# Read-out by direction, gate products of the merge moved into it, projection's first products moved into the merge, routing lists in two steps

## What was changed

The read-out's groups of four tiles are now all of one direction, direction 1 first; the load of direction 0 is the first in the queue. The order on TensorE, ScalarE and VectorE is written out anew. Both gate sums of the merge's tile 0 are made inside the read-out (`ahead`), in the two PSUM banks of the means. The merge leaves them out, makes its last modulation row inside its last "rp" products, and begins the first of the projection's sums with 3 of 8 products in the same banks (`AHEAD`). The routing makes the token list by itself, ahead of the slot list and the gates; the experts' first transposed tile is copied half by ScalarE, half by VectorE.

Read-out, queue and TensorE:

```diff
+def read_out(nc, g, I, ry, py, merged, pb, w_first, w_loaded, later, sums, next_loads, last_loads):
...
+        sqs = [later[:, 0:4 * SEQ].rearrange("p (q n) -> p q n", q=4), merged[:, 4:8, :]]
+        rs = later[:, 4 * SEQ:6 * SEQ].rearrange("p (v n) -> p v n", v=2)
+        GROUPS = [[(d, 4 * i + q) for q in range(4)] for d in (1, 0) for i in range(KT // 4)]
...
+        means = [sums[:, k * SEQ:k * SEQ + SEQ] for k in range(2)]
...
-                box(0)
                 sp.dma_start(y0[:, :, :, :].rearrange("p c k t -> p c (k t)"),
                              g["y_chunks"][0:1, :].rearrange("a (c p n) -> (a p) c n", c=LAT_CHUNKS, p=P)).then_inc(y_loaded, 16)
+                box(0)
+                box(1)
                 sp.dma_start(pb["pw"][:, :, :], I["pool_w"]).then_inc(pb["pw_loaded"], 16)
                 sp.dma_start(g2[:, :], I["g2"]).then_inc(loaded, 16)
-                for j in range(1, 4):
-                    box(j)
+                box(2)
+                box(3)
                 next_loads(sp)
+                sp.wait_ge(root_s, 8)
+                last_loads(sp)
...
+                    if n == 8:
...
-                    k = 2 * i + half
+                def gates_of(k):
...
+                def ahead(a, b):
+                    if a == 0:
+                        pe.wait_ge(w_loaded, 16)
+                        pe.wait_ge(cen_s, 16)
+                    for n in range(a, b):
+                        pe.matmul(means[n // KT], w_first[:, n, :], g["hT"][:, n % KT, CTX:TOK], start=(n % KT == 0), stop=(n % KT == KT - 1))
+                for q in range(4):
+                    mean(0, q)
+                mean(1, 0)
+                mean(1, 1)
+                variances(0)
+                mean(1, 2)
+                mean(1, 3)
+                mean(2, 0)
+                mean(2, 1)
                 pool_step(0)
+                mean(2, 2)
+                mean(2, 3)
+                spread_roots(0, 0)
+                spread_roots(0, 1)
+                variances(1)
                 pool_step(1)
+                spread_roots(1, 0)
+                spread_roots(1, 1)
+                variances(2)
+                pool_step(2)
+                pool_step(3)
+                for q in range(4):
+                    mean(3, q)
+                pool_step(4)
+                spread_roots(2, 0)
+                gates_of(0)
+                variances(3)
+                pool_step(5)
+                gates_of(1)
+                spread_roots(2, 1)
+                pool_step(6)
+                ahead(0, 2)
+                gates_of(2)
+                ahead(2, 4)
+                gates_of(3)
+                spread_roots(3, 0)
+                pool_step(7)
+                ahead(4, 5)
+                gates_of(4)
+                ahead(5, 7)
+                gates_of(5)
+                spread_roots(3, 1)
+                ahead(7, 9)
+                gates_of(6)
+                ahead(9, 11)
+                gates_of(7)
+                ahead(11, 2 * KT)
```

Read-out, ScalarE and VectorE:

```diff
+                act.activation(b2[:, :], chan[:, 33:41], ACT.Copy, scale=2.0)
+                squares(0)
+                squares(1)
+                inverse_roots(0)
+                squares(2)
+                read_pool(0)
+                inverse_roots(1)
+                read_pool(1)
+                for k in range(KT):
+                    act.activation(g["bonus"][:, k, :], g["bonus"][:, k, :], ACT.Identity, bias=b2[:, k:k + 1])
+                read_pool(2)
+                read_pool(3)
+                squares(3)
+                inverse_roots(2)
+                read_pool(4)
+                inverse_roots(3)
+                for n in (5, 6, 7):
+                    read_pool(n)
...
+                def scale(i, half):
                     dve.wait_ge(root_s, 2 * i + half + 1)
                     for v in range(2):
                         d, k = GROUPS[i][2 * half + v]
                         dve.tensor_tensor(tile(d, k), tile(d, k), by_chunk(roots[v][:, :]), ALU.mult).then_inc(yn_s, 1)
+                def finish(k):
                     out = ry[:, k, :]
-                    dve.drain()
                     dve.tensor_tensor(by_chunk(out), tile(0, k), tile(1, k), ALU.add)
                     dve.drain()
                     dve.scalar_tensor_tensor(out=out, in0=out, scalar=chan[:, 25 + k:26 + k], in1=g["bonus"][:, k, :], op0=ALU.mult, op1=ALU.add)
...
+                for i in range(3):
+                    centre(i)
+                for i in range(2):
                     for half in range(2):
-                        finish(i - 1, half)
+                        scale(i, half)
+                centre(3)
+                for i in (2, 3):
+                    for half in range(2):
+                        scale(i, half)
+                        dve.drain()
+                        for v in range(2):
+                            finish(4 * (i - 2) + 2 * half + v)
```

Merge and projection:

```diff
+AHEAD = 3
...
+        ps = [[sums[:, 0:SEQ], sums[:, SEQ:2 * SEQ]], []]
...
+                        if src is None and m == 0:
+                            continue
                         for k in range(n):
+                            if m == KT - 1 and name == "rp" and k == HK:
+                                rest(m, ps[0][2])
                             rhs = hT[:, k, CTX:TOK] if src is None else src[:, k, :]
+                            last = pe.matmul(ps[u][j], w[:, u, w0 + k, :], rhs, start=(k == 0), stop=(k == n - 1))
...
                 pe.wait_ge(merged_s, KT - 1)
-                rest(KT - 1, ps[0][0])
+                pe.wait_ge(w_out_loaded, 16)
+                for k in range(AHEAD):
+                    pe.matmul(sums[:, 0:512], merged[:, k, 0:P], w_out[:, k, 0:512], start=(k == 0), stop=False)
...
+                        if m:
+                            act.wait_ge(made[name], m)
+                        act.activation(sig[:, u, k, :], ps[u][k], ACT.Sigmoid).then_inc(opened, 1)
...
+                        dve.tensor_tensor(sig[:, u, k, :], sig[:, u, k, :], ps[u][2 + k], ALU.mult)
                         if k == 0 and m:
                             add_bias(m - 1, ps[u][0])
+                        if k == 0 and m == KT - 1:
+                            add_bias(m, ps[0][2])
-                add_bias(KT - 1, ps[0][0])
...
+        ps = [sums, ctx.enter_context(nc.psum_tensor("po_ps1", [P, D], F32))]
...
-                    for k in range(KT):
+                    for k in range(AHEAD if t + h == 0 else 0, KT):
                         last = pe.matmul(ps[t % 2][:, half(h)], merged[:, k, t * P:t * P + P], w[:, k, half(h)], start=(k == 0), stop=(k == KT - 1))
```

Routing (the scratch tiles in `hT` are laid out anew as well):

```diff
+                pool.drain().then_inc(cst, 1)
...
-                pool.wait_ge(tok_s, 1)
                 for p in range(2):
+                    pool.wait_ge(tok_s, p + 1)
...
-                pe.wait_ge(hot, 1)
                 for q in range(2 * NT):
-                    last = pe.matmul(pt[:, :, :].rearrange("p l n -> p (l n)"), row_hot[:, q, :], entries[:, q, :, :].rearrange("p l n -> p (l n)"), start=(q == 0), stop=(q == 2 * NT - 1))
+                    if q % NT == 0:
+                        pe.wait_ge(hot, q // NT + 1)
+                    last = pe.matmul(pt_tok[:, :], row_hot[:, q, :], entries[:, 0, q, :], start=(q == 0), stop=(q == 2 * NT - 1))
+                last.then_inc(listed, 1)
+                pe.wait_ge(hot, 3)
+                for q in range(2 * NT):
+                    last = pe.matmul(pt[:, :, :], row_hot[:, q, :], entries[:, 1:3, q, :], start=(q == 0), stop=(q == 2 * NT - 1))
                 last.then_inc(listed, 1)
...
+                dve.wait_ge(cst, 2)
...
-                for l, value in enumerate((tokid[:, 0, :], tokid[:, 1, :], R["gate"][:, :, :].rearrange("p j t -> p (j t)"))):
-                    dve.tensor_tensor(entries[:, :, l, :], tile_hot, value.unsqueeze(2).to_broadcast([P, 2 * NT, TILES]), ALU.mult)
+                of_tiles = lambda l, value: dve.tensor_tensor(entries[:, l, :, :], tile_hot, value.unsqueeze(2).to_broadcast([P, 2 * NT, TILES]), ALU.mult)
+                of_tiles(0, tokid[:, 0, :])
                 dve.drain()
-                tt(row_hot, at[:, :].unsqueeze(2).to_broadcast([P, 2 * NT, P]), row_n[:, :].unsqueeze(1).to_broadcast([P, 2 * NT, P]), ALU.is_equal)
+                for j in range(2):
+                    half = slice(j * NT, (j + 1) * NT)
+                    tt(row_hot[:, half, :], at[:, half].unsqueeze(2).to_broadcast([P, NT, P]), row_n[:, :].unsqueeze(1).to_broadcast([P, NT, P]), ALU.is_equal)
+                    dve.drain().then_inc(hot, 1)
+                of_tiles(1, tokid[:, 1, :])
+                of_tiles(2, R["gate"][:, :, :].rearrange("p j t -> p (j t)"))
...
                 tt(cmp, rank[:, :].unsqueeze(1).to_broadcast([P, NR, NR]), seq[:, :].unsqueeze(2).to_broadcast([P, NR, NR]), ALU.is_equal)
+                dve.wait_ge(listed, 1)
```

(112 more changed lines are left out.)

9 lines of the change are left out of this document (removed).

## The program it belongs to

```python
for d in range(2):                                       # two scan directions
    outs.append(group_norm(y[d], lnx_w, lnx_b) + bonus[d])
rwkv_y = (outs[0] + outs[1]) * (sigmoid(xg) @ g2)
g_pool, g_rwkv = sigmoid(gate_logits[:, :1024]), sigmoid(gate_logits[:, 1024:])
m = (g_pool * (pool_y @ pool_proj) + g_rwkv * (rwkv_y @ rwkv_proj)) @ w_out
h = x + gt1 * rmsnorm(m, g1)
u = modulate(rmsnorm(h, g2_), sh2, sc2)
group = argmax(u @ rg_w + rg_b)                          # one of 4 groups
top2 = top_k(softmax(u @ re_w + re_b within group), 2)   # two of its 8 experts
y = sum(gate_e * ((silu(u @ w_gate[e]) * (u @ w_up[e])) @ w_down[e]) for e in top2)
```

## Where the time went without the edit

| what | us |
|---|---|
| time, median of 3 (lowest, highest) | 1476.37 (1474.83, 1479.36) |
| the profiled execution: its own time / its span | 1479.76 / 1477.9 |
| read-out, first product to first product of the merge | 823.73 to 893.33 |
| merge, to the first product of the projection | to 1099.24 |
| projection and logits, to the first step of routing | to 1174.86 |
| routing, to the first transpose of the experts | to 1205.07 |
| experts and combination, to the end | to 1477.9 |
| TensorE busy, whole span | 1308.3 (89%) |
| DMA busy share and rate, 1300 to 1400 | 1.01, 423 to 424 GB/s |

### One profiled run, no edit

One profiled execution on the slowest core, in us unless ns is written; L12 is line 12 of the kernel. 1 busy time (PEld: TensorE's weight loads), 2 busy tenths in 40 slices (PEclk: granted clock), 3 DMA queues, 4 the chain that ended last, 5 costly groups with the idle time before them and its releaser, 6 DMA issues. The chain is left out here.

```text
span 1477.9 us, 37527 instructions
## 1 busy us (share of the span) xinstructions
PE 1308.3 (89%) x16496; PEld 788.3 (53%) x16496; DVE 619.7 (42%) x969; ACT 574.0 (39%) x958; POOL 232.6 (16%) x180
## 2 busy tenths in 40 slices
PE   4999999999899999999999789999999649988881
PEld 2455555554788888888888333444435423322220
DVE  1367776773555545455553273333331341110004
ACT  4244554551655566656554550000002303332222
POOL 0011122210322333333330000000000001111100
PEclk9899999999999999999999899999999759998996
DMA  9206655546222222222210606435328369999984
GB/s 376 108 26 169 179 174 164 178 117 194 76 86 78 75 75 82 82 76 75 80 54 11 249 0 256 178 122 199 141 85 340 141 279 384 423 423 423 424 329 190
DMA packets 106187, 263.11 MB, mean 178 GB/s; under 512 B 22691, under 2 KB 72099, under 8 KB 92723
## 3 DMA queue, kind: packets, MB, share of 16 engines
q1 hardware_dynamic: 101428, 252.44, 46.0%
q0 software_dynamic: 4608, 8.40, 1.5%
HBM read 224.09 MB, written 45.11 MB: 182 GB/s over the span
## 5 line engine op out<-in xcount | busy, mean ns | idle before, releaser
L380 PE MATMUL pr_ps<-hT,pr_w 128*128 128x512 f32 x384 | 170.5, 597 | 1.4 <-DVEq L99 1.4
L971 DVE COPY_PREDICATED rc_T<-masks_sb,rc_ps 128x512 f32<-128x512 uint32 x96 | 65.4, 731 | 153.7 <-PE rc_ps L760 153.7
L380 PEld LDWEIGHTS pr_ps<-hT,pr_w 128*128 128x128 f32 x384 | 71.6, 190 | 91.3 <-issue 89.0
L1249 PE MATMUL mg_ps<-hT,mg_w 128*128 128x512 f32 x256 | 112.6, 598 | 2.7 <-PEq L1028 2.7
L1249 PEld LDWEIGHTS mg_ps<-hT,mg_w 128*128 128x128 f32 x256 | 49.1, 192 | 65.1 <-issue 65.1
L1752 DVE TENSOR_TENSOR mg_w<-mg_w,ex_pgu 128x256 f32<-128x256 f32 x16 | 6.7, 421 | 175.7 <-ACT mg_w L1746 175.7
L1262 ACT ACTIVATE mg_sig<-mg_ps 128x512 f32<-128x512 f32 x16 | 9.6, 597 | 180.5 <-PE mg_ps L1249 180.5
L760 PE MATMUL rc_ps<-rc_T,rc_Z 64*64 64x64 f32 x3840 | 73.4, 221 | 6.9 <-issue 3.1
L911 ACT ACTIVATE rc_G<-rc_ps 128x512 f32<-128x512 f32 x120 | 66.4, 600 | 24.7 <-PE rc_ps L760 24.2
L733 PE MATMUL rc_ps<-masks_sb,rc_T 128*128 128x128 f32 x480 | 68.1, 282 | 5.6 <-DVE rc_Tf L969 5.3
L935 POOL TENSOR_TENSOR rc_Z<-rc_Z,masks_sb 64x512 f32<-64x512 f32 x48 | 65.3, 1360 | 43.5 <-ACT rc_Z L893 40.7
(11 more groups left out here) (356 smaller groups left out, 2615.3 us busy)
## 6 DMA issues: line engine op xcount, KB each, us to landing
bonus_sb<-in_ada_w SPq DMA_DIRECT2D x16, 1024.0 KB, 7.1
mg_w<-in_w_merge SPq DMA_DIRECT2D x8, 1792.0 KB, 7.2
pr_w<-in_w_prep SPq DMA_DIRECT2D x8, 1664.0 KB, 9.9
kr_chunks<-pr_KR SPq DMA_DIRECT2D x16, 768.0 KB, 4.2
bk_chunks<-pr_BK SPq DMA_DIRECT2D x16, 768.0 KB, 6.6
rc_BK<-bk_chunks SPq DMA_DIRECT2D x24, 512.0 KB, 4.2
rc_KR<-kr_chunks SPq DMA_DIRECT2D x24, 512.0 KB, 4.3
rwkv_y<-in_w_experts SPq DMA_DIRECT2D x5, 2048.0 KB
```

What stands on the lines that cost most here:

```text
L380: last = pe.matmul(lat_bank[:, :], wv[:, j * KT + kt, :], hT[:, kt, lat], start=(kt == 0), stop=(kt == KT - 1))
L971: dve.copy_predicated(T[u][:, d, :, :, :].rearrange("p q b t -> p b q t"), level(int(s[1:]), d), by_side).then_inc(dve_s, 1)
L1249: last = pe.matmul(ps[u][j][:, :], w[:, u, w0 + k, :], rhs, start=(k == 0), stop=(k == n - 1))
```

## Forecast, written ahead of the run

Stages run one after another up to the experts, where the weight stream sets the end; the read-out is bounded by TensorE and ScalarE's chains. Savings of 14 + 3.8 + 5 = 22.8 us give 1453.5 us, range 1446 to 1462 us.

## On the chip

Faster: a run takes 1.1% less time than it did.

The kernel with the change takes 1462.03 us, median of six executions (1453.95 to 1467.46); the kernel before, beside it, took 1476.98 us. The ratio is 0.9889 with a 95% interval of 0.9862 to 0.9916, some 15 us less by the medians. In a second set it was 0.9890 (0.9864 to 0.9916): 1469.01 against 1484.02 us. The intervals belong to the ratios; a ratio differs from the quotient of the medians by up to 0.0013 here, so that a gain in us is given by the medians, or by both.

What follows compares the result with a forecast made beforehand.

Steps and rivals of the forecast that it cites:

- Time saved ahead of the experts moves the end one for one: Expert stage: the stream of expert weights sets the end and keeps its size, so earlier savings carry through fully.
- Eight tiles of direction 1 fill the wait for the load: Read-out: eight tiles of direction 1 occupy TensorE, which waited for direction 0 until 834.89.
- About 14 us from the read-out: Read-out: lasts about as long as before with 16 gate products added; merge begins with pooling products, about 14 us gained.
- 3.8 us at the merge's end: Merge's end: bias row moved forward, some 1.2 us, and three projection products done in the gap, 2.6 us.
- the row's removal: Merge's end: moving the bias row forward, out of the gap before the projection, saves some 1.2 us.
- 5 us in the routing and the first copy: Routing and experts' first copy: shorter constants wait 1.1 us, earlier token list about 2.5 us, split copy 1.4 us.

## Review

### Why the prediction was right in its direction and too large in its gain

The main cause of the measured gain: 16 gate products of the merge's first tile, 15.2 us at the head of the merge before, are now done inside the read-out where TensorE idled. That shortens the stretch from the read-out's first mean to the merge's first pooling product from 84.8 to 78.3 us, the largest single part of the 15 us. With these products put back at the head of the merge, and all else of the change kept, the stretch was 84.8 us again and the time 0.9977 of the kernel before. With the products inside the read-out, but its old order, it was 79.3 us and the time 0.9924. With the old read-out and the products at the head of the merge, so that only the merge's end, the routing and the split copy were changed, it was 86.1 us and the time 0.9963.

**Time saved ahead of the experts moves the end one for one: held, within 2.8 us that stay open.** The forecast took the stream of expert weights to be as long as before. From the first pair's sigmoid to the end it took 259.0 us before and 256.2 us after, and 256.1 to 257.3 us in the six other traces of a changed kernel; the weight stream starts earlier and its loads are as long (41.18 and 39.49 us before, 40.88 and 39.47 after, the last two).

**Eight tiles of direction 1 fill the wait for the load: true, but worth nothing by itself.** The means of direction 1 run from the start, where TensorE waited until 834.89 for the load before. Yet with the new order alone, and the gate products back in the merge, the stretch stays at 84.8 us: TensorE then waits 1.48, 1.48 and 2.41 us at the roots, and 1.84, 1.85 and 1.75 us for VectorE, which has all the finishing left for the last two groups. The gate products are what TensorE does in those last waits. Only with them and a held clock does the order pay: 72.0 us in the new order with filled pauses, against 79.3 in the old order with the products, although the granted clock was 1.00 there too over the last 62 us.

**About 14 us from the read-out: measured 6.5. This is the step that failed.** The term was a sum of products at full speed: some 50 us of own work (TensorE was busy for 54.6 us of the old read-out) and 15.36 us added, so that the read-out would last about as long as before, 69.6 us; with the products in it, it lasted 78.3. It was sized without the clock. TensorE pauses for 1.48 us on VectorE's scaling and for 2.41 us on ScalarE's logarithm and exponential. The granted clock is 0.62 over the 9.1 us from the first of these pauses on and 0.66 over the 9.9 us behind the other, so mostly the lower level of 1.2 GHz instead of 2.4, and the eight instructions of a pooling step take 3.96 and 4.54 instead of 2.53 and 3.70 us. In all, the products behind the two pauses took 7.8 and 9.9 us; with seven useless products in the pauses the same ones took 4.6 and 6.6 us, at a granted clock of 1.00. The stretch fell to 72.0 us: 12.8 us less than before, close to the 14 us of the forecast. Some 1.0 us of the fall by 6.2 us comes from a faster start of that trace, ahead of the first pause, and the added products themselves cost 1.2 us. In time that was 1464.0 against 1469.0 us, 0.9861 (0.9840 to 0.9883) and 0.9890 (0.9864 to 0.9916) of the kernel before. The Trainium skill says on the page "TensorE: Matmul & The Clock Gate", in the section "What's actually happening", that "the default state is throttled, and activity releases the throttle"; the trace agrees behind these two pauses, with 0.62 and 0.66 against 1.00 where they are filled, but another pause of 1.48 us, between the two, was followed by a clock of 1.00. Why one pause costs the clock and another not is open.

**3.8 us at the merge's end: measured 2.3.** Three of eight first products are indeed done ahead, 2.57 us less in the projection (13.81 to 11.24 us up to the router's bias), and the way from the last step of the merge's block to the projection's first product there is 0.85 us shorter (3.88 to 3.03). What the term left out, by counting 1.2 us for the row's removal, is that the last modulation sum did not vanish: it now stands between the last products, with 1.05 us on TensorE's own path, and up to its last step the merge takes 1.16 us longer.

**5 us in the routing and the first copy: measured 3.2.** The first step waits 0.52 instead of 1.72 us for the constants (1.2 us, forecast 1.1); 0.33 us of it came back two steps later, in a wait whose cause the profile doesn't show. The first transposed tile is copied in 1.51 instead of 2.90 us, as forecast (1.4). The term that was too large is the token list: by itself it was to come 2.5 us earlier and came 0.9 us earlier within the routing, of which 0.45 reached the transposes. The 16 instructions for one table of 32 columns take as long as those for three tables did. First the kernel before, then the one after, TensorE's timeline in the routing:

```profile
1194.26 3.73 PE L1561 MATMUL rt_pt<-hT 128*128 128x96 f32 x16 [10.48 <-DVEq L1666]
```

```profile
1180.80 3.62 PE L1641 MATMUL rt_pt_tok<-hT 128*128 128x32 f32 x16 [9.35 <-DVEq L1753]
1184.24 3.65 PE L1645 MATMUL rt_pt<-hT 128*128 128x64 f32 x16
```

With a third of the columns they take 0.11 us less: the time goes by instruction here, not by column. The loads of the 16 weight tiles, 128x128 each time, fill it: 3.48 us before, 3.49 and 3.53 after, at a granted clock of 0.50. What was saved is VectorE's part: two tables and half of the row marks no longer stand ahead of TensorE's start, which comes 1.40 instead of 2.60 us after the step that the row marks are made from.

Together 6.5 + 2.3 + 3.2 = 12.0 us in the trace, where 22.8 us were forecast; the median moved by 15.0 us. The spans of the two traces differ by 17.5 us; the rest lies in 2.7 us ahead of the read-out and 2.8 us in the expert stage, where this change has no edit that accounts for them. The 12.0 us alone would have left the kernel near 1465 us, above the forecast range of 1446 to 1462 us; that the measured 1462.0 us came to its upper end is partly luck.

### What to carry to other kernels

Products moved from the head of one stage into the pauses of the one before can be a gain by themselves, as here; a new order beside them should be tried alone, as it may be worth nothing until something fills the waits that it leaves. When work is fitted into the gaps of an engine, size it with the clock that the gaps leave behind, not with the duration of a busy stretch: look for products of twice their usual duration behind a pause. Where rows show that the time goes by weight loads and not by columns, a product split off with fewer columns, because it is needed early, is hardly quicker than the whole.

### What the runs showed of the hardware

- Adding 7 products of 128x512 to TensorE's pauses in the read-out made the stretch from its first mean to the merge's first pooling product 6.2 us shorter (78.3 to 72.1 us), 5.3 us of it from the first root product on, where the filling can act: the granted clock of the stretch was 0.98 instead of 0.88.
- The clock does not fall at each pause: behind 1.48 us ended at 840.30 the products ran at the lower level until 848, behind an equal pause ended at 850.67 they did not. With the gate products put back, the pause of 2.41 us was followed by a granted clock of 1.00, where the changed kernel shows 0.66.
- Sixteen float32 instructions, each with a 128x128 weight tile, took 3.62, 3.65 and 3.73 us with 32, 64 and 96 columns at a granted clock of 0.50; their weight loads took 3.49, 3.53 and 3.48 us of it.
